# Moving a sample's projections from tile 1's weight stream to a stage of their own

### What is the reference?

```python
def layer(x, c, core, lw):
    sh1, sc1, gt1, sh2, sc2, gt2 = adaln(c, w_ada, b_ada)
    h = rmsnorm(x, g_norm1) * (1 + sc1) + sh1
    rq, rk, rv, rg, aq, ak, av = mixer_projections(h, w_in, g_qn, g_kn)   # h @ w_in: 1024 x 3584
    o_ret, o_att, state = core(rq, rk, rv, aq, ak, av)                    # retention, dilated attention
    x = x + gt1 * mixer_output(o_ret, rg, o_att, g_ret, w_out)
    h2 = rmsnorm(x, g_norm2) * (1 + sc2) + sh2
    x = x + gt2 * peer(h2, w_pq, sub_keys, peer_u, peer_v)                # 128 experts per token
    return x, state

y_p, ... = layer(x_prompt, c_prompt, prompt_core, lw)      # 1024 rows
y_s, ... = layer(x_sample, c_sample, sample_core, lw)      # 8 rows
```

### What does the change do?

The sample's products leave the loop of tile 1. They come in new pieces behind the last mixer, two chunks a step, with a `w_in` stream of their own (28 chunks of 512 KB) and results in the two halves of `psT`. Their store follows there. All later pieces of the sample move by `LATER` = 16 steps. `coef`, which shares its buffer with `hTs`, is cleared later.

```diff
+    LATER = 16
         def staged_s(n):
-            return raw[0:B, n, :] if n < 6 else h2[1][0:B, 0:HW]
+            return raw[0:B, n, :] if n < 6 else rows4[0:B, 0, :]
 # sync
-                    if t == 1:
-                        store_projection()
...
+            def chunk_in(c):
+                i = CHUNK0[T] + c
+                spq.wait_ge(s_wu, i - NB + 1)
+                ks, at = slice(c % 4 * CK, c % 4 * CK + CK), ORDER[c // 4] * HW
+                spq.dma_start(w[i % NB][:], w_in[:, ks, at:at + HW]).then_inc(s_w[i % NB], 16)
+
             spq.wait_ge(s_TA, 5 * T)
             spq.wait_ge(s_owk, 16 * T)
             spq.wait_ge(s_owv, 16 * T)
+            for c in range(NIN):
+                chunk_in(c)
+            store_projection()
...
             def chunk_s(c):
-                i = CHUNK0[T] + c
-                if c >= NB:
-                    spq.wait_ge(s_wu, i - NB + 1)
+                i = CHUNK0[T] + NIN + c
+                spq.wait_ge(s_wu, i - NB + 1)
 # scalar
-                        if t == 1:
-                            act.wait_ge(s_pjS, i + 1)
-                            act.activation(staged_s(i), psO[1][0:B, :], ACT.Copy).then_inc(s_evS, 1)
...
-                            if i == 0 and p == 0:
-                                act.wait_ge(s_pst, 16 * NPROJ)
...
-                yield late(3)
+                for n in range(NPROJ):
+                    yield late(3 + 2 * n)
+                    act.wait_ge(s_pjS, n + 1)
+                    act.activation(staged_s(n), psT[0:B, n % 2 * 512:n % 2 * 512 + 512], ACT.Copy).then_inc(s_evS, 1)
+                yield late(LATER + 3)
 # tensor (tile 1 now takes the branch `alone` of the tiles with one product a chunk)
-                                elif t == 1:
-                                    last = product(t, n, q, hT, psS[:, n % 2 * 512:n % 2 * 512 + 512])
-                                    if q == 3:
-                                        last.then_inc(s_pj, 1)
-                                    if q == 0 and n == 0:
-                                        pe.wait_ge(s_hTs, 1)
-                                    if q == 0 and n >= 1:
-                                        pe.wait_ge(s_evS, n)
-                                    last = product(t, n, q, hTs, psO[1][0:B, :])
-                                    last.then_inc(s_wu, 1)
...
-                    if t == 1:
-                        pe.wait_ge(s_evS, NPROJ)
...
-                yield late(5)
+                for n in range(NPROJ):
+                    for q in range(4):
+                        yield late(1 + (4 * n + q) // 2)
+                        if q == 0 and n == 0:
+                            pe.wait_ge(s_hTs, 1)
+                            pe.wait_ge(s_TA, 5 * T)
+                        if q == 0 and n >= 2:
+                            pe.wait_ge(s_evS, n - 1)
+                        last = product(T, n, q, hTs, psT[0:B, n % 2 * 512:n % 2 * 512 + 512])
+                        last.then_inc(s_wu, 1)
+                        if q == 3:
+                            pe.wait_ge(s_wu, CHUNK0[T] + 4 * n + 4)
+                            pe.sem_inc(s_pjS, 1)
+                yield late(LATER + 5)
 # vector
-                    if t == 1:
-                        dve.wait_ge(s_pst, 16 * NPROJ)
...
-                step(dve.memset(coef[:], 0.0))
-                yield late(2)
+                yield late(LATER + 2)
...
                         if q == 1:
                             dve.wait_ge(s_spc, 4)
+                            step(dve.memset(coef[:], 0.0))
```

More of the change, by code:

```diff
@@ L818, in front @@
                             turned_rqk()
-                        elif t == 1:
-                            yield mark_read(t, 3)
-                            second(3)
                         yield mark_read(t, 4)
@@ L873, in front @@
                         queries(t)
-                yield late(3)
+                for n in range(NPROJ):
[3 more added lines that the diff above has]
+                yield late(LATER + 3)
                 act.wait_ge(s_varS, 1)
                 act.activation(st_s[:, 4:6], st_s[:, 2:4], ACT.Sqrt).then_inc(s_stdS, 1)
-                yield late(6)
+                yield late(LATER + 6)
                 act.wait_ge(s_z, 3)
@@ L886, in front @@
                 act.activation(srg_s, pj[:, 3, :], ACT.Silu).then_inc(s_siluS, 1)
-                yield late(13)
+                yield late(LATER + 13)
                 act.wait_ge(s_maxS, 1)
                 act.activation(S, S, ACT.Exp, bias=st_s[:, 11:12]).then_inc(s_expS, 1)
-                yield late(16)
+                yield late(LATER + 16)
                 act.wait_ge(s_PTS, 1)
@@ L894, in front @@
                    .then_inc(s_pp, 1)
-                yield late(18)
+                yield late(LATER + 18)
                 act.wait_ge(s_varS, 2)
                 act.activation(st_s[:, 9:10], st_s[:, 8:9], ACT.Sqrt).then_inc(s_stdS, 1)
-                yield late(33)
+                yield late(LATER + 33)
                 act.wait_ge(s_varS, 3)
                 act.activation(stB[:, 2:3], stB[:, 1:2], ACT.Sqrt).then_inc(s_stdS, 1)
-                yield late(36)
+                yield late(LATER + 36)
                 act.wait_ge(s_spT, 1)
                 act.activation(h2sT, psO[1][:, 0:KT * B].rearrange("p (k b) -> p k b", b=B), ACT.Copy).then_inc(s_spc, 1)
-                yield late(42)
+                yield late(LATER + 42)
                 act.wait_ge(s_spT, 2)
                 act.activation(q_s, psT[0:B, :], ACT.Copy).then_inc(s_spc, 1)
-                yield late(44)
+                yield late(LATER + 44)
                 act.wait_ge(s_spT, 3)
@@ L910, in front @@
                                psO[1][:, 0:HP * B].rearrange("p (h b) -> p h b", b=B), ACT.Copy).then_inc(s_spc, 1)
-                yield late(46)
+                yield late(LATER + 46)
                 act.wait_ge(s_spT, 4)
@@ L1068, in front @@
                                         pe.sem_inc(s_pjB, 1)
-                                elif t == 1:
-                                    last = product(t, n, q, hT, psS[:, n % 2 * 512:n % 2 * 512 + 512])
-                                    if q == 3:
-                                        last.then_inc(s_pj, 1)
-                                    if q == 0 and n == 0:
-                                        pe.wait_ge(s_hTs, 1)
-                                    if q == 0 and n >= 1:
-                                        pe.wait_ge(s_evS, n)
-                                    last = product(t, n, q, hTs, psO[1][0:B, :])
-                                    last.then_inc(s_wu, 1)
-                                    if q == 3:
-                                        pe.wait_ge(s_wu, CHUNK0[t] + 4 * n + 4)
-                                        pe.sem_inc(s_pjS, 1)
                                 else:
@@ L1188, in front @@
                 for n in range(LOTS):
-                    yield late(7 + n)
+                    yield late(LATER + 7 + n)
                     if n == 0:
                         pe.wait_ge(s_qp, 2)
-                        pe.wait_ge(s_TA, 5 * T)
+                        pe.wait_ge(s_evS, NPROJ)
                     pe.wait_ge(s_kv[n % KVBUF], 16 * (n // KVBUF + 1))
@@ L1199, in front @@
                     last.then_inc(s_kvu, 1)
-                yield late(15)
+                yield late(LATER + 15)
                 pe.wait_ge(s_PS, 1)
@@ L1205, in front @@
                 for n in range(LOTS, 2 * LOTS):
-                    yield late(17 + n - LOTS)
+                    yield late(LATER + 17 + n - LOTS)
                     if n == LOTS:
@@ L1215, in front @@
                     last.then_inc(s_kvu, 1)
-                yield late(25)
+                yield late(LATER + 25)
                 pe.wait_ge(s_mld, 16)
@@ L1231, in front @@
                 for k in range(KT):
-                    yield late(27 + k // 2)
+                    yield late(LATER + 27 + k // 2)
                     if k == 0:
@@ L1235, in front @@
                     across_s(k, mixTs, psS)
-                pe.wait_ge(s_wu, CHUNK0[T] + KT)
+                pe.wait_ge(s_wu, CHUNK0[T] + NIN + KT)
                 pe.sem_inc(s_wo, 1)
-                yield late(35)
+                yield late(LATER + 35)
                 pe.wait_ge(s_h2s, 1)
@@ L1243, in front @@
                 for k in range(KT):
-                    yield late(37 + k // 2)
+                    yield late(LATER + 37 + k // 2)
                     if k == 0:
@@ L1247, in front @@
                     across_s(KT + k, h2sT, psT)
-                pe.wait_ge(s_wu, CHUNK0[T] + 2 * KT)
+                pe.wait_ge(s_wu, CHUNK0[T] + NIN + 2 * KT)
                 pe.sem_inc(s_spT, 1)
-                yield late(43)
+                yield late(LATER + 43)
                 pe.wait_ge(s_spc, 2)
@@ L1254, in front @@
                 last.then_inc(s_spT, 1)
-                yield late(45)
```

(23 more changed lines are left out.)

### What does the profiler show before the change?

One profiled execution on the slowest core, in us unless ns is written; L12 is line 12 of the kernel. 1 busy time (PEld: TensorE's weight loads), 2 busy tenths in 40 slices (PEclk: granted clock), 3 DMA queues, 4 the chain that ended last, 5 costly groups with the idle time before them and its releaser, 6 DMA issues.

```text
span 3400.5 us, 35944 instructions
## 1 busy us (share of the span) xinstructions
PE 2464.1 (72%) x12243; PEld 1738.5 (51%) x12243; DVE 2256.9 (66%) x5380; ACT 2046.7 (60%) x3431; POOL 1171.7 (34%) x1040
## 2 busy tenths in 40 slices
PE   8866967797766767887667767877668765567555
PEld 1333454555545645556556545556556644444543
DVE  0135376667768766668778767669768777676674
ACT  0213385656858756668668656568667666555563
POOL 0002133333434333334434334333333334333442
PEclk9977979897888788997888888998888887788777
DMA  8647899999999999999999999999999999999997
GB/s 312 216 146 284 280 384 417 409 414 408 398 419 394 416 417 415 415 416 406 417 410 387 416 418 412 415 417 391 420 413 381 382 420 402 403 385 417 420 421 312
DMA packets 241135, 1311.53 MB, mean 386 GB/s; under 512 B 29075, under 2 KB 29587, under 8 KB 107702
## 3 DMA queue, kind: packets, MB, share of 16 engines
q0 software_dynamic: 148608, 1082.20, 78.1%
q1 hardware_dynamic: 92342, 227.03, 18.0%
HBM read 1294.97 MB, written 14.16 MB: 385 GB/s over the span
## 4 chain that ended last, share of the span: by engine, by line
DMA 36%; PE 24%; ACT 16%; DVE 15%; issue 4%; POOL 2%; POOLq 0%; DVEq 0%; PEldq 0%; ACTq 0%
DMA pr_ring<-uv,pr_expert 31%; PE pairA L1285 9%; ACT pr_ring L946 8%; DVE pr_ring L1687 7%; PE pairS L970 5%; PE pairS L987 4%; PE bank L970 3%; POOL pr_ring L713 2%; DMA sb_w<-w_pq 2%; ACT pr_act_h L942 2%; DMA sb_w<-w_out 2%; ACT L939 2%; ACT L852 1%; ACT pr_act_h L939 1%; PE bank L1149 1%
## 5 line engine op out<-in xcount | busy, mean ns | idle before, releaser
L713 POOL DMA_INDIRECT pr_ring<-uv,pr_expert x1024 | 1158.5, 1131 | 2084.4 <-PE pairA L1285 1800.3
L1285 PE MATMUL pairA<-sb_ident,pr_ring 128*128 128x128 f32 x8192 | 1267.0, 321 | 795.5 <-ACT pr_ring L946 780.7
L1687 DVE CUSTOM_DVE_ANT_0 pr_ring<-pr_ring,pr_h 128x1024 f32<-128x1024 f32 x1024 | 1239.2, 1223 | 664.9 <-DMA pr_ring<-uv,pr_expert 652.9
L1285 PEld LDWEIGHTS pairA<-sb_ident,pr_ring 128*128 128x128 f32 x8192 | 1139.3, 168 | 1002.4 <-ACT pr_ring L946 927.6
L946 ACT ACTIVATE pr_ring<-pr_ring,pr_act_h 128x1024 f32<-128x1024 f32 x1024 | 1120.1, 1141 | 16.7
L939 ACT ACTIVATE pr_act_h<-pr_dot 128x2 f32<-128x2 f32 x512 | 103.9, 203 | 939.6 <-DVE pr_dot L1687 938.2
L970 PE MATMUL pairS<-sb_w,pr_hT 128*128 128x512 f32 x560 | 267.7, 606 | 4.7 <-ACT pr_hT L748 2.0
L942 ACT ACTIVATE pr_act_h<-pr_act_h,pr_gate_h 128x1 f32<-128x1 f32 x1024 | 245.9, 287 | 16.8
L939 ACT ACT_TABLE_LOAD x134 | 171.9, 1283 | 11.9 <-DVE pr_dot L1687 9.6
L970 PE MATMUL bank<-sb_w,pr_sp 128*128 128x512 f32 x336 | 157.9, 592 | 0.0
L970 PEld LDWEIGHTS pairS<-sb_w,pr_hT 128*128 128x128 f32 x560 | 101.2, 196 | 106.7 <-issue 100.4
(11 more groups left out here) (301 smaller groups left out, 2117.8 us busy)
## 6 DMA issues: line engine op xcount, KB each, us to landing
sb_w<-w_in SPq DMA_DIRECT2D x140, 512.0 KB, 11.3
sb_w<-w_out SPq DMA_DIRECT2D x72, 512.0 KB, 10.3
sb_w<-w_pq SPq DMA_DIRECT2D x72, 512.0 KB, 11.9
ad_w<-w_ada SPq DMA_DIRECT2D x12, 2048.0 KB, 8.0
pr_ring<-uv,pr_expert POOLq DMA_INDIRECT x1024, 12.9
pr_rows<-h SPq DMA_DIRECT2D x10, 512.0 KB, 7.3
pr_sp<-x_all SPq DMA_DIRECT2D x8, 512.0 KB, 8.4
pr_pt<-h SPq DMA_DIRECT2D x8, 512.0 KB, 11.9
```

The costliest lines, as they stand in the source:

```text
L713: pool.indirect_dma_start(ring[r][:], None, a["uv"], bass.IndirectOffsetOnAxis(ap=index, axis=0)).then_inc(s_g[r], 16)
L1285: last = pe.matmul(psA[:, k * P:(k + 1) * P], ring[s % RING][:, D + k * P:D + (k + 1) * P], ident[:], start=(h == 0 and s == 0 and k % 4 = ...
L1687: last = dve.tensor_tensor_reduce(ring[r][:, 0:D], ring[r][:, 0:D], h2[t % 2][:], 1.0, 0.0, ALU.mult, ALU.add, dot[:, s:s + 1])
```

### How long did it take before?

| | |
|---|---|
| time, median of 3 runs | 3402.99 us (3392.45 to 3407.43) |
| the profiled execution | 3402.28 us, span 3400.5 us |
| granted TensorE clock over the span | 0.853 of full speed |
| TensorE matmul busy | 2464.1 us (72%) |
| VectorE busy | 2256.9 us (66%) |
| ScalarE busy | 2046.7 us (60%) |
| GpSimd busy | 1171.7 us (34%) |
| DMA | 1311.53 MB, mean 386 GB/s |
| shares of the chain that ended last | DMA 36%, PE 24%, ACT 16%, DVE 15% |

### What was predicted before the run?

The prediction took TensorE to bound tile 1's projections and the DMA engines to bound the stage behind the last mixer. Its terms gave 3403 - 30 + 37 = 3410 us, range 3388 to 3432.

### Did it help?

Change in run time: +0.69%.

The changed kernel takes 3422.9 us (median of 6 runs, 3417.16 to 3428.51) against 3400.6 us before (6 runs on the same chip): ratio 1.0069, 95% interval 1.0054 to 1.0083. It is slower by 22 us. The profiled execution has a span of 3425.2 us and moves 1326.21 MB, 14.7 MB more than before, at a mean of 387 GB/s (before: 386); the granted clock is 0.85 (before: 0.853).

The account below looks back on a forecast made before the run.

Parts of the forecast that it names:

- The gain at tile 1: Tile 1's projections, bound by TensorE: about 52 us of work goes, transfers allow a gain of 25 to 35 us, 30 likeliest.
- The late bytes: Behind the last mixer, w_in loaded again: 14.7 MB at 418 GB/s into full DMA engines, 35 us.
- The products: Behind the last mixer: chunks and transposes take TensorE 7.1 us a step against about 7.5 us of transfers, room for most.
- VectorE's wait: Behind the last mixer: VectorE awaiting the reloaded projections, counted among likely stalls of a few microseconds; whole late cost 37 us.
- The sum: Whole kernel: 3403 - 30 + 37 = 3410 us, no change by half a per cent.
- the likeliest case: Whole kernel: time within 0.5% of the kernel before, chance 0.60.
- the slower one: Whole kernel: slower than the kernel before by over 0.5%, chance 0.27.
- The prediction's own way to the slower side: Late chunks, TensorE's in-order stalls, store and reload don't overlap with gathers: cost 55 us, gain 25, so 3433 us.

### Why was the prediction right in its gain and short in its cost?

- **The main cause of the outcome.** Moving the projections costs more at the end than it saves at tile 1, because behind the last mixer they need w_in a second time, in a stage already full of transfers, and because VectorE then sits idle for 29.8 us until loads that are issued behind the projections' store have landed. Without any late projections the kernel took 3371.4 us; with the late products but neither bytes nor the long wait 3382.6 us; with the wait as well 3395.2 us; with the bytes as well, which is the changed kernel, 3422.9 us. So of 51.5 us of late cost 11.2 are the products and what goes with them, 12.6 the wait and 27.7 the bytes. Taken out in the other order the wait is 13.8 us (3409.1 us with the later pieces moved four steps on) and the bytes 26.5. Taken against the kernel before that ran beside each run, the three are 9, 13 to 15 and 27 to 29 us.
- **The gain at tile 1: right.** The prediction read TensorE as the limit there (39.4 to 39.6 of 40 us busy at clock 1.00, DMA at 257 to 293 GB/s) and said that about 52 us of work would go but the transfers would allow only 25 to 35, likeliest 30. The stage's products now span 88.3 us, not 119.4, the DMA rate rose to 367 and 391 GB/s, and the half of the change that only takes work away brought 28 to 30 us (3371.4 against 3399.8 us, ratio 0.9913). TensorE now waits for chunks there (us in total, times, longest, from 290 to 420 us):

```profile
PE pairS L973 <- DMA sb_w<-w_in: 15.3, 8, 3.4
```

  In the kernel before, no such line stands among the waits of that stretch. The limit moved from the engine towards the transfers, which fits that 52 us of work were worth 30. The Trainium skill (DMA: Bandwidth & Descriptors, section Issuing engines are not separate DMA queues) says that transfers issued by sync and by GpSimd run on the same 16 DMA engines and interleave. By that rule weight chunks and gathers share one budget; the trace agrees: a chunk's landing in this stage went from 4.4 to 8.1 us as the gathers sped up.
- **The late bytes: right in kind, 35 us for 27 measured.** 14.7 MB at 418 GB/s gave 35 us; taking the bytes away brought 26.5 to 27.7 us. Two things fit the gap, and they were not tried apart. Without the bytes those steps move only 350 to 356 GB/s, and TensorE is the busier one, so there was a little room for bytes. And the loads cut to 8 KB still took 7 us to land, so not all of their cost was taken away. Bytes and products together cost 38 to 39 us (3371.4 to 3409.1 us, or 11.2 + 27.7), so the sum of both was close to the 37 us that the prediction took for the whole stage.
- **The products: put at nothing, 9 to 11 us with what goes with them.** The prediction counted 7.1 us of TensorE work a step at full clock against 7.5 us of transfers, and so gave the products no term of their own. The 7.1 is wrong: at clock 1.00 the traces show 3.6 us for two chunks and 1.9 to 2.0 for sixteen transposes, 5.5 to 5.6 in all (in the kernel before a chunk of the sample took 1.88 us and sixteen transposes 1.94). Against the full transfers of 7.5 us that leaves more room than the prediction thought. Yet with the bytes gone the kernel still took 9 to 11 us more than without the products.
- **The step that failed: VectorE's wait.** The prediction named it and took it for small. It gave all stalls, with "when VectorE awaits the reloaded projections" among them, "a few microseconds", 2 us net. The wait was 29.8 us long and worth 13 to 15 us. The projections are complete only at the 15th step of the late stage, VectorE wants them at the 18th, and the diff puts the store, its completion, the reload, six small loads and 1 MB of state in between, issued one behind the other; the cache and weight loads behind them are in flight at the same time. The trace of the kernel before could have warned: there VectorE already waited 9.9 us for the state, though its last load was issued 20 us ahead of the need and landed in 29.7 us. Behind the projections' store it was issued 4 us after the need and landed in 25.9 us: 24 us of lead lost and 4 us of landing won are the 20 us by which the wait grew. The ring holds 8 slots, 4 steps of gathers; once they were full no new gather was issued until VectorE went on. With the later pieces moved four steps on the wait was gone and the kernel took 3409.1 us; with the state's loads issued ahead of the store instead it was 6.1 us.
- **The sum.** 3403 - 30 + 37 gave 3410; with the measured terms it is 3401 - 29 + 51 = 3423. The time lies inside the range of 3388 to 3432, but the likeliest case, within half a per cent, was not the one that came; it was the slower one, at 0.27. Part of the closeness is luck: the bytes were put some 7 us too high, which hides part of the 22 us that the products and the wait were put too low. The prediction's own way to the slower side was nearer to what happened: it named late chunks, stalls and the store and reload of the projections, at a cost of 55 us and a gain of 25 (51 and 29 measured). Its 3433 us lay 1 us outside the stated range.

### What carries over to other kernels?

Work shared with a stream that is loaded anyway costs compute only; given a stream of its own it costs bytes too, and where the gathers already fill the DMA engines most of that is paid in time (27 of an estimated 35 us here). Take a stretch's gain from what limits it next (here the transfers), not from the work removed. When a piece moves, count the steps between its result and its first reader, and look at what else stands behind it in the issuing queue: loads that do not depend on it should be issued ahead of it, or the reader moved on: four steps later, a change of one number, brought 14 us here.

### What did the runs show of the hardware that was not expected?

- A DMA share of 1.0 is not a full rate. While VectorE waited, the 16 engines counted as 1.03 and 1.02 busy and moved 311 and 245 GB/s, where the stretch from 3250 to 3300 us of the same trace, at the same share of 1.02, moves 419. The transfers in flight then included the reload of the projections, whose rows are 256 bytes, but they are not needed for it: in the run that issues the state's loads ahead of the projections' store, the stretches from 2860 to 2870 and 2870 to 2880 us have shares of 1.03 and 1.02 at 340 and 292 GB/s, over 100 us before that reload. What these bursts have in common are the state's four loads and six small ones; which of them lowers the rate was not tried.
- The 256 KB loads of the sample's state took 22.6 to 25.9 us to land in the changed kernel, 29.7 us (the last of the four) in the kernel before and 32.6 to 35.7 us in the run that issues them early; the 512 KB chunks of w_in took a median of 11.3 us over the whole kernel before. The Trainium skill (DMA: Bandwidth & Descriptors, section Bandwidth) has 6.15 us for a 1 MB load issued from GpSimd. No run here shows that figure; an estimate from it would have put four 256 KB loads at some 6 us.
- A wait of VectorE need not cost time. The 9.9 us for the state in the kernel before are absent from the trace of the kernel with no products of the sample at either place, which yet needs as long for the last stage (771.1 us from the start of the sixth tile's output addition to the end, against 769.8 us). That fits 9.9 us that were free, where 29.8 us cost 13 to 15; but it is one trace of each, and executions of one kernel differ by as much as the 9.9 us.
